# Latents split ahead of their norm, and a new order for the end of attention

## The diff under test

Ahead of the attention:

- `h` is no longer normed before the two latents. In each group of W2, behind the residual's addition, ScalarE writes `a_hi = h * kv_src` (`source_hi`) and `b_hi = h * norm_mix` (`query_hi`), and VectorE the low parts (`source_lo`, `query_lo`). The split of the next unit on VectorE stands behind `source_lo`. ScalarE's split of `U_Q` moves behind the last group's copies.
- The sums of the last two blocks move from the end of W2 into the key/value latent, behind its block 6.
- `eps_mean` holds eps * (m + eps) per token; the latents' roots are taken from s + eps * (m + eps) (`latent_mean`, `latent_std`). The rope part of the keys is multiplied by the source's factor behind the rotation.
- The split of head unit 0 is taken apart: its first portion ahead of the rotation, the second behind the key/value latent's norm. The query latent is in banks 2, 7 and 0, with a semaphore per block (`q_down_psum`). Its sums on PE stand behind the values of the first tile of head 0, and `evacuate_values(0)` behind the query latent's norm.

At the end of attention the loop on PE stops at step 15, and steps 16 to 19 are written out: one block of the output projection behind each turn of probabilities, four blocks of unit 1 ahead of the last blocks of unit 0. `values(j)` and `turn_probs(j)` hold the code that stood in the loop. ScalarE's and VectorE's orders in these steps stay as they are.

```diff
@@ -213,6 +213,7 @@
         h = dense.sb("h", [P, KD, T])
         normed = dense.sb("normed", [P, KD, T])
         transition = dense.at
+        k_pe, mean_sq, eps_mean = (normed[:, k, :] for k in range(KD - 3, KD))
...
+        QUERY_BANKS = (B[2], B[7], B[0])
...
-        def residual_scalar(act, tag, added, first, per, cols=slice(0, T)):
-
+        def source_hi(act, q):
+
+            for k in (2 * q, 2 * q + 1):
+                act.wait_ge(S("w2_added"), k + 1)
+                act.activation(a_hi[:, k, :], h[:, k, :], ACT.Copy, scale=prm("kv_src", k)).then_inc(S("n2_hi"), 1)
+
+        def query_hi(act, q):
+            for k in (2 * q, 2 * q + 1):
+                act.activation(b_hi[:, k, OUT_COLS], h[:, k, OUT_COLS], ACT.Copy,
+                               scale=prm("norm_mix", KD + k)).then_inc(S("n2b_hi"), 1)
+
+        def source_lo(dve, q):
+            for k in (2 * q, 2 * q + 1):
+                dve.wait_ge(S("n2_hi"), k + 1)
+                dve.scalar_tensor_tensor(a_lo[:, k, :], h[:, k, :], prm("kv_src", k), a_hi[:, k, :].bitcast(F32),
+                                         ALU.mult, ALU.subtract).then_inc(S("n2_lo"), 1)
+
+        def query_lo(dve, q):
+            for k in (2 * q, 2 * q + 1):
+                dve.wait_ge(S("n2b_hi"), k + 1)
+                dve.scalar_tensor_tensor(b_lo[:, k, OUT_COLS], h[:, k, OUT_COLS], prm("norm_mix", KD + k),
+                                         b_hi[:, k, OUT_COLS].bitcast(F32), ALU.mult,
+                                         ALU.subtract).then_inc(S("n2b_lo"), 1)
+
+        def residual_scalar(act):
             for q in range(4):
-                for n in range(per):
-                    hi_of(act, first + per * q + n + 2)
+                hi_of(act, U_W2 + 2 * q + 2)
+                if q < 3:
+                    hi_of(act, U_W2 + 2 * q + 3)
                 if q == 0:
                     norm_table(act)
+                source_hi(act, q)
+                for k in (2 * q, 2 * q + 1):
+                    norm_square(act, "n2", k, h[:, k, :])
+                query_hi(act, q)
+            hi_of(act, U_Q)
+
+        def residual_vector(dve):
+
+            for q in range(4):
+                lo_of(dve, U_W2 + 2 * q + 2)
+                dve.wait_ge(S("w_used"), U_W2 + 2 * (q + 1))
                 for j in range(2):
                     k = 2 * q + j
-                    act.wait_ge(S(added), k + 1)
-                    norm_square(act, tag, k, h[:, k, cols], cols.stop - cols.start)
-
-        def residual_vector(dve, added, first, per, cols=slice(0, T)):
-
-            for q in range(4):
-                for n in range(per - 1):
-                    lo_of(dve, first + per * q + 2 + n)
-                dve.wait_ge(S("w_used"), first + per * (q + 1))
-                for j in range(2):
-                    k = 2 * q + j
-                    dve.tensor_tensor(h[:, k, cols], B[2 * (q % 2) + j][:, 0:cols.stop - cols.start], h[:, k, cols],
-                                      ALU.add).then_inc(S(added), 1)
-                lo_of(dve, first + per * q + per + 1)
+                    dve.tensor_tensor(h[:, k, :], B[2 * (q % 2) + j][:, 0:T], h[:, k, :],
+                                      ALU.add).then_inc(S("w2_added"), 1)
+                source_lo(dve, q)
+                if q == 3:
+                    query_lo(dve, q)
+                lo_of(dve, U_W2 + 2 * q + 3)
+                if q < 3:
+                    query_lo(dve, q)
...
-            for k in (KD - 2, KD - 1):
-                norm_sum(pe, tag, k, KD, B[7], t)
...
-            residual_scalar(act, "n2", "w2_added", U_W2, 2)
+            residual_scalar(act)
             norm_std(act, "n2", KD, B[7])
-            norm_hi(act, "n2", KD, a_hi)
-            norm_hi(act, "n2b", KD, b_hi, OUT_COLS)
-            norm_table(act)
-            for k in range(KC):
-                act.wait_ge(S("latent_kv_ready"), k + 1)
-                norm_square(act, "nk", k, latent_kv[:, k, :])
             act.wait_ge(S("const_landed"), 16)
             for b in range(2):
@@ -1234,16 +1257,23 @@
                 last = act.activation(k_head[96:96 + N_CHUNKS, b, :], const[96:96 + N_CHUNKS, C_KMASK:C_KMASK + T],
                                       ACT.Copy)
             last.then_inc(S("mask_rows"), 1)
-            hi_of(act, U_H)
-
-            act.wait_ge(S("summed"), SUMMED_AT["nk"] + KC)
-            norm_std(act, "nk", KC, B[7])
+            for k in range(KC):
+                act.wait_ge(S("latent_kv_ready"), k + 1)
+                norm_square(act, "nk", k, latent_kv[:, k, :])
+            hi_of(act, U_H, (0,))
+
+            def latent_std(n, t):
+                act.wait_ge(S("mean_ready"), n + 1)
+                act.activation(std[:, 0:t], mean_sq[:, 0:t], ACT.Sqrt).then_inc(S("std_ready"), 1)
+
+            act.wait_ge(S("rstd_ready"), NORMS.index("n2") + 1)
+            latent_std(0, T)
+            hi_of(act, U_H, (1,))
             norm_hi(act, "nk", KC, c_hi)
             for k in range(KQ):
                 act.wait_ge(S("latent_q_ready"), k + 1)
                 norm_square(act, "nq", k, latent_q[:, k, :], T2)
-            act.wait_ge(S("rstd_ready"), NORMS.index("nk") + 1)
-            norm_std(act, "nq", KQ, B[6], T2)
+            latent_std(1, T2)
             norm_hi(act, "nq", KQ, cq_hi, slice(0, T2))
...
-            residual_vector(dve, "w2_added", U_W2, 2)
+            residual_vector(dve)
...
+            dve.wait_ge(S("std_ready"), NORMS.index("n2") + 1)
+            dve.tensor_scalar(eps_mean[:, :], B[7][:, 0:T], EPS / D, EPS * EPS, ALU.mult,
+                              ALU.add).then_inc(S("eps_mean_ready"), 1)
             norm_inv(dve, "n2")
-            norm_scale(dve, "n2", KD, h, lambda k: prm("kv_src", k), a_hi, a_lo)
-            norm_scale(dve, "n2b", KD, h, lambda k: prm("norm_mix", KD + k), b_hi, b_lo, OUT_COLS)
             dve.wait_ge(S("w_used"), U_KV + 1)
             for k in range(KC):
                 dve.tensor_copy(latent_kv[:, k, :], B[k][:, 0:T]).then_inc(S("latent_kv_ready"), 1)
+            lo_of(dve, U_H, (0,))
+
+            def latent_mean(tag, n, bank, cols):
+                dve.wait_ge(S("summed"), SUMMED_AT[tag] + n)
+                dve.wait_ge(S("eps_mean_ready"), 1)
+                dve.scalar_tensor_tensor(mean_sq[:, 0:cols.stop - cols.start], bank[:, 0:cols.stop - cols.start],
+                                         1.0 / (n * P), eps_mean[:, cols], ALU.mult, ALU.add)\
+                    .then_inc(S("mean_ready"), 1)
             dve.wait_ge(S("const_landed"), 16)
-            rope(dve, B[2], [k_head[NOPE:QH, 0, :], k_head[NOPE:QH, 1, :]], link)
-            link(dve.memset(n_max[:, :, :], 0.0))
-            lo_of(dve, U_H)
+            rope(dve, B[4], [k_pe[NOPE:QH, :]], link)
+            latent_mean("nk", KC, B[6], slice(0, T))
+            for b in range(2):
+                last = dve.tensor_tensor(k_head[NOPE:QH, b, :], k_pe[NOPE:QH, :], rstd[NOPE:QH, :], ALU.mult)
+            link(last)
             norm_inv(dve, "nk")
             norm_scale(dve, "nk", KC, latent_kv, lambda k: prm("kv_lat", k), c_hi, c_lo)
-            dve.wait_ge(S("w_used"), U_Q + 1)
+            link(dve.memset(n_max[:, :, :], 0.0))
+            lo_of(dve, U_H, (1,))
             for k in range(KQ):
-                dve.tensor_copy(latent_q[:, k, :], B[3 + k][:, 0:T2]).then_inc(S("latent_q_ready"), 1)
+                dve.wait_ge(S("q_down_psum"), k + 1)
+                dve.tensor_copy(latent_q[:, k, :], QUERY_BANKS[k][:, 0:T2]).then_inc(S("latent_q_ready"), 1)
+            latent_mean("nq", KQ, B[1], OUT_COLS)
             norm_inv(dve, "nq", T2)
+            norm_scale(dve, "nq", KQ, latent_q, lambda k: prm("q_lat", k), cq_hi, cq_lo, slice(0, T2))
             evacuate_values(0)
-            norm_scale(dve, "nq", KQ, latent_q, lambda k: prm("q_lat", k), cq_hi, cq_lo, slice(0, T2))
...
-                for n, col in enumerate((0, P, 192)):
-                    last = three(pe, B[n][:, 0:T], wh[:, k, col:col + P], wl[:, k, col:col + P], a_hi[:, k, :],
+                for bank, col in zip((B[0], B[1], B[4]), (0, P, 192)):
+                    last = three(pe, bank[:, 0:T], wh[:, k, col:col + P], wl[:, k, col:col + P], a_hi[:, k, :],
                                  a_lo[:, k, :], k == 0, k == KD - 1)
+                if k == KD - 2:
+                    for kk in (KD - 2, KD - 1):
+                        norm_sum(pe, "n2", kk, KD, B[7])
             last.then_inc(S("w_used"), 1)
             pe.wait_ge(S("n2b_lo"), KD)
             pe.wait_ge(S("w_lo_ready"), U_Q + 1)
             for n in range(KQ):
-                last = product(pe, U_Q % 2, 3072, 8, P * n, B[3 + n], b_hi, b_lo, cols=OUT_COLS)
                 if n == 1:
                     for k in range(KC):
-                        norm_sum(pe, "nk", k, KC, B[7])
-            last.then_inc(S("w_used"), 1)
-            for k in range(KQ):
-                norm_sum(pe, "nq", k, KQ, B[6], T2)
```

(74 more changed lines are left out.)

27 lines of the change are left out of this document (2 added, 25 removed).

## What the kernel has to compute

```
hs    = rmsnorm(h, g_src);   ckv = hs @ w_down          # 1024 -> 256 + 32
c_lat = rmsnorm(ckv[:, :256], g_latent)
k_pe  = rope(ckv[:, 256:]);  kv = c_lat @ w_up           # 16 heads x (64 + 64)
hn    = rmsnorm(h, norm_mix)
c_q   = rmsnorm(hn @ w_dq, g_q);  q = c_q @ w_uq         # 1024 -> 384 -> 16 x 96
p     = softmax(mask(q_nope k_nope + rope(q_pe) k_pe) * scale)
h     = h + (p @ v) @ w_o
```

## The kernel as it stood

| | us |
|---|---|
| median of three runs | 1485.34 |
| lowest and highest | 1483.59, 1485.56 |
| the profiled execution | 1483.73 |
| its span in the profile | 1481.9 |
| W2 stage ends, first head's query product starts | 301.5, 342.2 |
| last head's scores, transposes of the token rows start | 418.4, 451.5 |
| mixture's first product starts | 484.3 |

### Its profile

One profiled execution on the slowest core, in us unless ns is written; L12 is line 12 of the kernel. 1 busy time (PEld: TensorE's weight loads), 2 busy tenths in 40 slices (PEclk: granted clock), 3 DMA queues, 4 the chain that ended last, 5 costly groups with the idle time before them and its releaser, 6 DMA issues.

```text
span 1481.9 us, 21510 instructions
## 1 busy us (share of the span) xinstructions
PE 1430.1 (97%) x7602; PEld 1226.6 (83%) x7602; DVE 1173.9 (79%) x1395; ACT 1013.2 (68%) x1260; POOL 26.9 (2%) x29
## 2 busy tenths in 40 slices
PE   9999999978988999999999999999999999999995
PEld 8889999977978788788788888878888888888884
DVE  7866665485635789888888888888888889888895
ACT  6866664345535677777777777777777777777773
POOL 0000000000000000000000000000000000001000
PEclk9999999998978999999999999999999999999998
DMA  9435556453221899999999999999999999999990
GB/s 277 143 111 173 170 171 225 161 174 117 73 86 56 306 368 373 369 375 375 351 382 377 347 370 380 378 357 369 376 352 377 381 347 384 377 363 365 394 369 31
DMA packets 211960, 427.17 MB, mean 288 GB/s; under 512 B 8000, under 2 KB 63808, under 8 KB 211904
## 3 DMA queue, kind: packets, MB, share of 16 engines
q1 hardware_dynamic: 208848, 415.88, 77.9%
q0 software_dynamic: 2912, 10.49, 1.8%
q10 hardware_dynamic: 144, 0.06, 0.0%
HBM read 420.63 MB, written 5.77 MB: 288 GB/s over the span
## 4 chain that ended last, share of the span: by engine, by line
PE 89%; DVE 4%; ACT 4%; issue 2%; DMA 1%; DVEq 0%; ACTq 0%; POOL 0%; POOLq 0%
PE bank L780 21%; PE bank L782 21%; PE bank L781 21%; PE bank L412 6%; PE bank L413 6%; PE bank L414 6%; PE bank L718 2%; PE bank L474 1%; PE bank L514 1%; ACT m_hi L653 1%; DVE m_lo L659 1%; PE bank L1968 1%; DMA raw<-in_rnn_w_in 1%; ACT w_hi L457 1%; DVE normed L536 0%
## 5 line engine op out<-in xcount | busy, mean ns | idle before, releaser
L659 DVE TENSOR_TENSOR m_lo<-m_raw,m_hi 128x1024 fp32r<-128x1024 f32 x672 | 790.2, 1220 | 108.0 <-ACT m_hi L653 107.6
L653 ACT ACTIVATE m_hi<-m_raw 128x1024 fp32r<-128x1024 f32 x672 | 674.2, 1053 | 230.1 <-PE bank L782 230.1
L780 PE MATMUL bank<-m_hi,xe_hi 128*128 128x512 f32 x896 | 358.3, 400 | 2.1 <-issue 2.1
L782 PE MATMUL bank<-m_hi,xe_lo 128*128 128x512 f32 x896 | 354.1, 395 | 0.0
L781 PE MATMUL bank<-m_lo,xe_hi 128*128 128x512 f32 x896 | 353.9, 395 | 0.0
L780 PEld LDWEIGHTS bank<-m_hi,xe_hi 128*128 128x128 f32 x896 | 169.3, 189 | 39.8 <-issue 2.2
L782 PEld LDWEIGHTS bank<-m_hi,xe_lo 128*128 128x128 f32 x896 | 169.0, 189 | 39.7
L781 PEld LDWEIGHTS bank<-m_lo,xe_hi 128*128 128x128 f32 x896 | 169.3, 189 | 37.8
L780 PE MATMUL bank<-m_hi,gt_hi 128*128 128x512 f32 x448 | 178.1, 397 | 1.0 <-DVE gt_lo L848 1.0
L782 PE MATMUL bank<-m_hi,gt_lo 128*128 128x512 f32 x448 | 177.1, 395 | 0.0
L781 PE MATMUL bank<-m_lo,gt_hi 128*128 128x512 f32 x448 | 176.8, 395 | 0.0
(11 more groups left out here) (269 smaller groups left out, 1403.3 us busy)
## 6 DMA issues: line engine op xcount, KB each, us to landing
m_raw<-in_moe_w SPq DMA_DIRECT2D x336, 1024.0 KB, 6.2
raw<-in_ffn_w SPq DMA_DIRECT2D x22, 1024.0 KB, 5.1
raw<-in_ffn_w SPq DMA_DIRECT2D x8, 1408.0 KB, 6.1
raw<-in_rnn_w_in SPq DMA_DIRECT2D x7, 1024.0 KB, 9.3
raw<-in_attn_w_out SPq DMA_DIRECT2D x4, 1024.0 KB, 5.1
y_rows<-y_rows POOLq DMA_DIRECT2D x7, 512.0 KB, 6.3
raw<-in_rnn_w_out SPq DMA_DIRECT2D x3, 1024.0 KB, 5.2
raw<-in_q_w_up SPq DMA_DIRECT2D x4, 576.0 KB, 5.4
```

The source lines that it names most:

```text
L653: act.activation(m_hi[:, u % SPLIT, cols], m_raw[:, u % RAW, cols], ACT.Copy).then_inc(S("m_hi_ready"), 1)
L659: dve.tensor_tensor(m_lo[:, u % SPLIT, cols], m_raw[:, u % RAW, cols], m_hi[:, u % SPLIT, cols].bitcast(F32), ALU.subtract).then_inc(S("m_ ...
L780: pe.matmul(o, xh, wh, start=first, stop=False)
L782: return pe.matmul(o, xl, wh, start=False, stop=last)
```

## A guess before measuring

TensorE, busy 97% of the span, was taken as the bound, through idle time or clock. Latents 5.6 (W2's wait included) plus end of attention 12.2 gave 17.8 us: 1465.9 profiled, 1467.5 as median; range 1463 to 1475.5.

## Timing with the edit

The kernel now needs 1.3% less time.

The changed kernel takes 1464.55 us (median of four runs, 1463.44 to 1465.06); before, in the same series, 1485.26. The ratio is 0.9866 with a 95% interval of 0.9854 to 0.9878. The forecast was 1467.5 with a range of 1463.0 to 1475.5: the time lies in the range, 3 us under the forecast.

The account below looks back on a forecast made before the run.

Parts of the forecast that it names:

- W2: Down projection's last groups: PE waits 0.45 us for VectorE's split of unit 3's weights in group 0; bounds 0 and 2.
- the drain that the Trainium skill adds: ScalarE's table load in W2: a drain of about 1.38 us on top, making the wait 1.8 instead of 0.45 us.
- Latents: From W2 to the first head's query product: start at 336.6 for 342.2, gain 5.6 us with W2's wait included.
- PE's pause: Ahead of the first head's values: PE idle about 5 us at 322 to 327, ended by VectorE.
- this chain on VectorE: Behind the key/value latent: VectorE's norm, rope, scaling and split set the end; PE starts the values at 326.9.
- Heads: The heads after the first query product: same code, clock history and loads, so they shift as a whole, gain 0.
- The slower rival: Heads: the clock does not rise after the new 5 us pause; 1492.5 us if half is slow; chance 0.05.
- End of attention: From 418.4 us to the token rows: blocks behind turns cover waits and keep the clock, gain 12.2 us.
- the 97.1 that the prediction named: From the first head's query product to the first transposes of the token rows: 97.1 us instead of 109.3.
- the two rules of the Trainium skill's page: Clock at the end of attention: one blames long waits of PE, the other says short idles between matmul groups are enough.
- its first rival: End of attention: the clock falls again, costing 6.3 us; gain 11.5 in all, 1473.8 us; chance 0.13.
- Behind the tail: The mixture behind the end of attention: PE sets its pace, an earlier start ends it earlier by as much; cost nothing.

Follow-up runs that it names:

- the rearranged norm: Query latent's copies, squares and sums moved earlier, against the kernel with ScalarE's early split of the first half of the head weights: 1459.74 us.
- one kernel run twice: The kernel with the split first, the heads' split early and the query latent's norm early, against the changed kernel: 1459.74 us, then 1460.07.
- the filled tail: Two blocks of six needless matmuls behind the turns of probabilities of heads 13 and 14, against the kernel before: 1477.48 us against 1483.13.
- the kernel with the needless blocks ahead of the turns: Two blocks of six needless matmuls ahead of turns of probabilities 13 and 14, against the kernel before: 1480.58 us against 1483.66.
- the kernel without the second unit's blocks: The changed kernel with the four blocks of output projection unit 1 moved back to the end: 1468.49 us, again 1469.04.

## Review

### Why the prediction was right, and where its numbers were off

**W2.** Right. PE waited once, in group 0, for 0.47 us (forecast 0.45). The stage lost 0.72 in all, and with the split ahead of source_lo all of it came back (51.41); the 0.25 beyond the wait, which I put down to PE's restart, was not in the sum. The load of the table again took 1.28 us with the next activation 0.02 us behind it, so the drain that the Trainium skill adds ("ScalarE: Activation LUTs", "What ACT_TABLE_LOAD costs") shows in neither trace; with it the wait would have been 1.8 us.

**Latents.** Right, with each step within some 0.5 us of its place, all in a stage that starts 1.5 us later than in my count (303.39 for 301.9). The values were to start 25.0 us behind the last addition and did at 24.97; the first query product 34.7 behind it, and did at 34.63. PE's pause was 4.68 us for 5. The prediction's claim that this chain on VectorE sets the end was tested by shortening it: taking out its wait of 1.72 us brought the end 1.5 to 2.1 us nearer, and the rearranged norm 3.2 us more.

**Heads.** They were to shift as a whole. They became 0.84 us shorter, but so did they in the kernel with the new tail alone (75.59), where nothing ahead of them was changed, and one kernel run twice gives 75.80 and 76.76. That is a difference between executions: the trace of before is one of the two in which the first heads ran nearly all at half clock (0.52, for 0.66 in the changed kernel), so the clock's history was not the same, as the forecast had taken it to be, and the gain was the larger for it. The slower rival (the clock stays low in the heads) did not come: from 347.5 on it was 1.00. But the half clock in its first 8 us, which I had left in the sum as given, is worth 2.6 us (2.0 to 3.0 in the stage).

**End of attention.** Mechanism right, size 0.7 us over: 11.5 for 12.2. The term that was mis-sized is PE's own work. I summed 20.5 us and 0.55 of waits from 418.4, which is 20.6 from the point of the table; it took 21.3 with no wait listed. (From 418.4 its terms end at 439.4 to 439.5, where it wrote 439.3; that is 0.1 to 0.2 of the miss.) The sixteen blocks take 12.4 us instead of 11.3: behind a turn or a group of values the first matmul of a block holds up the next for 0.20 to 0.23 us instead of 0.118, and gaps of some 0.14 stand ahead of 418.49, 424.72 and 430.62. Two of the four groups of values take 1.68 us instead of 1.57. The 0.55 of waits, against that, did not come as listed waits. From the first query product to the token rows it was 96.95 us for the 97.1 that the prediction named; that this fits better than its two parts is luck, as the heads' 0.84 made up for the 0.7 of the tail. That the clock, not the waits, was the larger part of the old loss is shown by the filled tail: 6 us come back with the waits replaced by work of equal length. Of the two rules of the Trainium skill's page "TensorE: Matmul & The Clock Gate" that the prediction weighed, the short idles of "A second HAM failure mode: psum-queue depth-cycling" are nearer to the old order, where the clock fell with no listed wait but one of 0.69 us since the last block. But the same two waits stand in the kernel with the needless blocks ahead of the turns, and there the clock holds; and in the kernel without the second unit's blocks it holds through 0.24 and 1.41 us. So the short idles alone do not decide it in this kernel. What made the difference in these runs was whether a block of six 256-column matmuls, needed or needless, stood among the values and turns, which is what the prediction had set against its first rival.

**Behind the tail.** Missed: forecast 0, seen 2.1 us, 0.97 from the token rows to the mixture and 1.10 in the mixture, in code that is the same. In seven of the fourteen traces of the study the mixture takes 996.2 to 996.7 us, in the other seven 997.4 to 998.5, and the windows at its start tell them apart: the first seven are at 1.00 in the first 4 us of it, the others fall there to half clock for most of these 4 us (0.57 to 0.59 over them), as above. The first seven all had their clock back earlier in the gather (0.97 or more in the 4 us ahead of the mixture, against 0.93 or less). All seven are kernels with the whole new end of attention; the other seven are the six without it, and the one with needless matmuls in the first heads (997.40), which has it. So the new order goes with this gain in seven of eight traces and the old or an incomplete one in none of six; tail and this gain make 13.6 us, and the order alone measured 13.8. But the eighth trace shows that something ahead of the tail can take it away again. What links an order to the clock 30 us behind it was not tested and stays open.

**What is left of the 3 us.** 1.15 us were lost ahead of W2, in code that is the same; the first addition there comes between 249.72 and 252.14 over the traces of the study. And I took the profiled execution to lie 1.6 us below the median of before and carried that over, where the changed kernel's profiled execution, at 1465.06, lay 0.5 above its median: 2.1 of the 3 us. The rest is the 0.8 us by which the span's gain, 18.6, exceeds the forecast 17.8, the sum of the misses above, some up and some down.

### What to carry to other kernels

A tail of small products that wait for one another can cost more by TensorE's clock than by the waits (here 6 us against 1.4): look at the granted clock of the stretch and of the one behind it, and set a block of later work behind each step of the chain. A needless block in the same place is a cheap test of that, and where no real work is left, as in the first heads here, it can be worth keeping. A norm that scales a token as a whole can be taken behind the product; here the chain on VectorE behind it then became the bound, and its order was worth another 4 us.

### What the runs showed of the hardware

More work made the kernel faster three times, each time with a higher clock: 12 needless matmuls by 5.7 us in the place of two waits and by 3.1 us beside them, 42 by 2.6 us in the first heads. The clock fell in the old tail 1 to 2 us behind the first of two waits of 0.69 us, and held through both once two more blocks stood among the values and turns. In the first heads the same code ran at 0.50 to 0.52 in two traces and at 0.66 in eleven, which moved the stage by about 1 us. And time changed behind the code that changed: of the gain, 2.1 us came behind the new order's end, up to 30 us later, where the clock was back sooner in the gather and a dip at the mixture's start was gone.
